# Paged index keys and DSA rows fetched by one indirect transfer per decoding request, and two key columns scored per weight load

### What does this kernel compute?

```python
# per layer and decoding request; page_table (8, 32), caches (n_phys = 320, 128, ...)
ki_all = concat([cache_dsa_idx_k[page_table].reshape(8, 4096, 64), ki], axis=1)
r  = relu(einsum('bthd,bld->bthl', qi, ki_all) * 64 ** -0.5)      # 8 heads x 64
sc = einsum('bthl,bth->btl', r, wi * 8 ** -0.5)
idx = lax.top_k(sc, 256)[1]                                        # exact; ties to the lower position
kv_sel = rows idx of cache_dsa_kv[page_table] (2 x 2 heads x 64) or of the new token
yb = softmax(qb . k_sel * 64 ** -0.5) . v_sel                      # 8 query heads, 2 kv heads
```

### Which lines change?

- A new stage at the start computes `block_of`: for each request and partition p the number of a block of 32 consecutive keys, four times the page's number plus the quarter p modulo 4. At the end of a layer the numbers move on to the next layer's part of the caches.
- `gather` fetches a request's whole index keys (128 partitions of 8 KB) or DSA rows (128 partitions of 32 KB) by one indirect transfer that GpSimd issues. Two semaphores for these live through the whole program; `all_landed` resets them at a stage's end.
- Partition p holds keys 32p to 32p+31. Two columns of keys, turned together, are now one weight load of 128 rows; the queries stand twice in a tile with zeros between, so one matmul gives 16 columns. The scores of requests alternate between two banks.
- The ranks of equal scores are summed along a partition first and over the partitions after.

```diff
@@ -117,12 +121,20 @@
...
         ptab = sb(ctx, "ptab", [1, DB * NPG], I32)
+        ptT = sb(ctx, "ptT", [NPG, DB], I32)
+        ptf = sb(ctx, "ptf", [NPG, DB])
+        fours = sb(ctx, "fours", [NPG, NPG, 4])
+        quarter = sb(ctx, "quarter", [P, 1], I32)
+        quart = sb(ctx, "quart", [P, 1])
+        blockf = sb(ctx, "blockf", [P, DB])
+        block_of = sb(ctx, "block_of", [P, DB], U32)
...
@@ -139,8 +151,11 @@
+                with nc.allow_non_contiguous_dma("256 page numbers, turned"):
+                    sp.dma_start(ptT[:, :], io["page_table"].rearrange("b n -> n b")).then_inc(S("init_t"), 16)
                 sp.wait_ge(S("init_x"), 32)
                 sp.wait_ge(S("init_c"), 48)
+                sp.wait_ge(S("init_t"), 16)
...
@@ -149,6 +164,52 @@
+
+        with stage() as c0:
+            block = c0.enter_context(nc.Block())
+
+            @block.gpsimd
+            def _(pool):
+                pool.iota(quarter[:, :], [[0, 1]], base=0, channel_multiplier=1).then_inc(S("bl_iota"), 1)
+
+            @block.vector
+            def _(dv):
+                tick = Tick(S("bl_tick"))
+                tick.on(dv.tensor_copy(fours[:, :, :], ident[0:NPG, 0:NPG].unsqueeze(2).to_broadcast([NPG, NPG, 4])))
+                tick.on(dv.tensor_copy(ptf[:, :], ptT[:, :]))
+                dv.wait_ge(tick.sem, tick.n)
+                dv.tensor_scalar(ptf[:, :], ptf[:, :], 0.0, float(NPHYS - 1), ALU.max, ALU.min).then_inc(S("bl_in"), 1)
+                dv.wait_ge(S("bl_iota"), 1)
+                tick.on(dv.tensor_scalar(quarter[:, :], quarter[:, :], 3, None, ALU.bitwise_and))
+                dv.wait_ge(tick.sem, tick.n)
+                tick.on(dv.tensor_copy(quart[:, :], quarter[:, :]))
+                dv.wait_ge(tick.sem, tick.n)
+                dv.wait_ge(S("bl_mm"), 1)
+                tick.on(dv.tensor_scalar(blockf[:, :], PS[:, 0, 0:DB], 4.0, quart[:, 0:1], ALU.mult, ALU.add))
+                dv.wait_ge(tick.sem, tick.n)
+                tick.on(dv.tensor_copy(block_of[:, :], blockf[:, :]))
+
+            @block.tensor
+            def _(pe):
+                pe.wait_ge(S("bl_in"), 1)
+                pe.matmul(PS[:, 0, 0:DB], fours[:, :, :].rearrange("g n a -> g (n a)"), ptf[:, :], start=True, stop=True) \
+                    .then_inc(S("bl_mm"), 1)
+
+        def gather(eng, dst, cache, b):
+
+            n = cache.shape[0] * cache.shape[1] * 4
+            src = cache.rearrange("l n (a k) d -> (l n a) (k d)", a=4) if len(cache.shape) == 4 else \
+                cache.rearrange("l n (a k) c v d -> (l n a) (k c v d)", a=4)
+            return eng.indirect_dma_start(out=dst, out_offset=None, in_=src,
+                                          in_offset=bass.IndirectOffsetOnAxis(ap=block_of[:, b:b + 1], axis=0),
+                                          bounds_check=n - 1, oob_is_err=False)
+
+        def all_landed(eng, n):
+
+            nums = sorted(s.num for s in landed.values())
+            for q in range(2):
+                eng.wait_ge(S(f"gathered{q}"), 16 * ((n + 1 - q) // 2))
+            eng.dma_reset(range(nums[0], nums[-1] + 1))
@@ -1114,7 +1175,7 @@
-            R = 6
+            R = 2
             NIG = NPG // IG
             NQ = DB * NG
             groups = [(b, g) for b in range(DB) for g in range(NIG)] + [(-1, 0)]
@@ -1122,10 +1183,10 @@
             E0 = B0 + STEPS
 
             def bg(c):
-                kp = [sb(c, f"kp{i}", [P, IG, DH]) for i in range(R)]
+                kp = [sb(c, f"kp{i}", [P, NPG, DH]) for i in range(R)]
                 kpT = sb(c, "kpT", [P, 512])
                 kne = sb(c, "kne", [P, DB, DH])
-                qT = sb(c, "qiTd", [P, DB, H])
+                qT = sb(c, "qiTd", [P, DB + 1, 2 * H])
-                tot = sb(c, "ixd_tot", [P, DB, NG])
-                tin = sb(c, "ixd_tin", [P, DB, NG])
+                tot = sb(c, "ixd_tot", [P, DB])
+                tin = sb(c, "ixd_tin", [P, DB])
                 tick = Tick(S("id_tick"))
-                numbers = []
@@ -1146,39 +1206,32 @@
+                        eng.wait_ge(S("id_zero"), 2)
                         with nc.allow_non_contiguous_dma("the decoding queries, turned"):
                             for e in range(2):
                                 for b in range(DB):
-                                    eng.dma_start(qT[64 * e:64 * e + 64, b, :],
+                                    eng.dma_start(qT[64 * e:64 * e + 64, b, e * H:(e + 1) * H],
                                                   z[l, b, QI:QI + W].rearrange("(h d) -> d h", d=DH)) \
                                         .then_inc(S("id_c"), 16)
-                        eng.wait_ge(S("id_zero"), 1)
                         eng.dma_start(kne[0:1, :, :], z[l, :, KI:KI + DH].rearrange("(o b) d -> o b d", o=1)) \
                             .then_inc(S("id_kn"), 16)
-                    if k < len(groups) - 1:
-                        b, g = groups[k]
-                        if k >= R:
-                            eng.wait_ge(S("id_turn"), k - R + 1)
-                        if k % 2 == 0:
-                            numbers[:] = pages(eng, k * IG, 2 * IG)
-                        for i, v in enumerate(numbers[k % 2 * IG:k % 2 * IG + IG]):
-                            eng.dma_start(kp[k % R][:, i, :], io["cache_dsa_idx_k"][l, v]).then_inc(S(f"id_k{k % R}"), 16)
 
                     if 0 <= G < len(groups):
                         b, g = groups[G]
                         eng.wait_ge(S("id_tout"), G + 1)
-                        if b >= 1 and g == 0:
-                            eng.wait_ge(S("id_sc"), 2 * b)
+                        if b >= 2 and g == 0:
+                            eng.wait_ge(S("id_sc"), b - 1)
                         if b < 0:
-                            eng.wait_ge(S("id_sc"), 2 * DB)
-                        for i in range(IG):
-                            s_ = slice(64 * (i % 2), 64 * (i % 2) + 64)
-
-                            q = (g * IG + i) // 2 * H
-                            ins = eng.matmul(PS[:, 5 + i % 2, q:q + H], kpT[s_, (i // 2) * P:(i // 2 + 1) * P],
-                                             qT[s_, b if b >= 0 else i, :], start=True, stop=True)
+                            eng.wait_ge(S("id_sc"), DB - 1)
+                        flat = qT[:, :, :].rearrange("p b e -> p (b e)")
+                        for i in range(0, IG, 2):
+                            q = (g * IG + i) * H
+                            w = qT[:, b, :] if b >= 0 else \
+                                flat[:, 2 * H * i:2 * H * i + 6 * H].rearrange("p (a e) -> p a e", a=2)[:, :, 0:H]
+                            ins = eng.matmul(PS[:, 5 + b % 2 if b >= 0 else 5, q:q + 2 * H],
+                                             kpT[:, (i // 2) * P:(i // 2 + 1) * P], w, start=True, stop=True)
                         ins.then_inc(S("id_mm"), 1)
@@ -1186,8 +1239,8 @@
                         if G == 0:
                             eng.wait_ge(S("id_c"), 16 * (2 + 3 * DB))
                         if b >= 0:
-                            eng.wait_ge(S(f"id_k{G % R}"), 16 * IG * (G // R + 1))
-                            src = kp[G % R]
+                            eng.wait_ge(S(f"gathered{b % R}"), 16 * (b // R + 1))
+                            src = kp[b % R][:, g * IG:(g + 1) * IG, :]
                         else:
@@ -1202,9 +1255,8 @@
                         eng.matmul(PS[:, 7, 0:DB], ones[:, :], c1[:, :], start=True, stop=True).then_inc(S("id_cnt"), 1)
                     if k == E0:
                         eng.wait_ge(S("id_e"), 1)
-                        ef = e_[:, :, :].rearrange("p b g -> p (b g)")
-                        eng.matmul(PS[:, 5, 0:NQ], tri[:, :], ef, start=True, stop=True)
-                        eng.matmul(PS[:, 6, 0:NQ], ones[:, :], ef, start=True, stop=True)
+                        eng.matmul(PS[:, 5, 0:DB], tri[:, :], tot[:, :], start=True, stop=True)
+                        eng.matmul(PS[:, 6, 0:DB], ones[:, :], tot[:, :], start=True, stop=True)
                         eng.matmul(PS[:, 7, 0:DB], ones[:, :], c1[:, :], start=True, stop=True).then_inc(S("id_pre"), 1)
@@ -1216,11 +1268,17 @@
                         eng.copy(kpT[:, :], PS[:, 4, :]).then_inc(S("id_tout"), 1)
 
                 def pool(eng, k):
+                    if k < DB:
+                        if k >= R:
+                            eng.wait_ge(S("id_turn"), NIG * (k - R + 1))
+                        gather(eng, kp[k % R][:, :, :].rearrange("p k d -> p (k d)"), io["cache_dsa_idx_k"], k) \
+                            .then_inc(S(f"gathered{k % R}"), 16)
                     if k == B0 - 1:
                         eng.wait_ge(S("id_rng"), 1)
                         eng.partition_all_reduce(hi[:, :], m1[:, :], P, RED.max).then_inc(S("id_red"), 1)
                         eng.wait_ge(S("id_rng"), 2)
                         eng.partition_all_reduce(lo[:, :], t_[:, :], P, RED.max).then_inc(S("id_red"), 1)
```

(91 more changed lines are left out.)

### What does the profiler show before the change?

One profiled execution on the slowest core, in us unless ns is written; L12 is line 12 of the kernel. 1 busy time (PEld: TensorE's weight loads), 2 busy tenths in 40 slices (PEclk: granted clock), 3 DMA queues, 4 the chain that ended last, 5 costly groups with the idle time before them and its releaser, 6 DMA issues. The chain is left out here.

```text
span 6638.2 us, 61628 instructions
## 1 busy us (share of the span) xinstructions
PE 5244.2 (79%) x20264; PEld 3206.1 (48%) x20264; DVE 2472.6 (37%) x5049; ACT 1068.4 (16%) x2064; POOL 62.7 (1%) x80
## 2 busy tenths in 40 slices
PE   8766759882697689999987667598825977899989
PEld 3343414661365656664344434146613656566644
DVE  0287441728741111113112874417287411111131
ACT  0011200025132210000010112000251322100000
POOL 0000000000000000000000000000000000000000
PEclk9867779855797579999997677798557975799999
DMA  3167560120013122101121675511200131221010
GB/s 106 49 203 256 170 199 25 20 51 1 13 39 86 51 64 83 38 19 58 38 82 48 205 257 165 189 36 20 49 4 13 32 90 54 64 83 38 19 65 31
DMA packets 505100, 517.02 MB, mean 78 GB/s; under 512 B 232157, under 2 KB 318750, under 8 KB 504696
## 3 DMA queue, kind: packets, MB, share of 16 engines
q1 hardware_dynamic: 431048, 510.89, 24.3%
q10 hardware_dynamic: 73728, 2.13, 0.6%
HBM read 492.84 MB, written 25.17 MB: 78 GB/s over the span
## 5 line engine op out<-in xcount | busy, mean ns | idle before, releaser
L1727 PE MATMUL PS<-xT,wg 128*128 128x344 f32 x2304 | 695.0, 455 | 14.7 <-DMA Y<-in_w_a_dram 14.7
L1727 PEld LDWEIGHTS PS<-xT,wg 128*128 128x128 f32 x2304 | 440.3, 191 | 245.2 <-DMA Y<-in_w_a_dram 14.9
L317 PE MATMUL PS<-pf_w,xT 128*128 128x512 f32 (+3 forms) x1152 | 426.2, 522 | 9.8 <-DMA pf_w<-in_w_in_dram 9.8
L317 PE MATMUL PS<-pi_w,xT 128*128 128x128 f32 (+7 forms) x1440 | 311.4, 370 | 12.0 <-DMA pi_w<-in_w_in_dram 12.0
L1569 DVE SCALAR_TENSOR_TENSOR cv<-uT,cwT,cv 128x1024 f32<-128x1024 f32 x240 | 307.7, 1282 | 6.1
L317 PEld LDWEIGHTS PS<-pf_w,xT 128*128 128x128 f32 (+1 forms) x1152 | 198.4, 198 | 218.9 <-issue 208.8
L894 PE MATMUL PS<-vga,Pda 128*8 128x512 f32 x768 | 139.2, 812 | 161.4 <-DMA vga<-in_cache_fox_kv_dram 157.4
L317 PE MATMUL PS<-pu_w,xT 128*128 128x512 f32 (+1 forms) x576 | 256.5, 604 | 11.1 <-DMA pu_w<-in_w_in_dram 11.1
L317 PEld LDWEIGHTS PS<-pi_w,xT 128*128 128x128 f32 (+1 forms) x1440 | 214.0, 198 | 90.6 <-issue 67.4
L1825 PE MATMUL PS<-wo,mT 128*128 128x512 f32 (+1 forms) x576 | 247.9, 592 | 4.3 <-PEq L111 4.3
L493 PE MATMUL PS<-kT,fx_qz 128*128 128x512 f32 (+3 forms) x384 | 216.8, 687 | 42.0 <-DVE fx_nc L554 42.0
(11 more groups left out here) (428 smaller groups left out, 7769.9 us busy)
## 6 DMA issues: line engine op xcount, KB each, us to landing
kga<-in_cache_fox_kv_dram SPq DMA_DIRECT2D x384, 256.0 KB, 3.3
vga<-in_cache_fox_kv_dram SPq DMA_DIRECT2D x384, 256.0 KB, 4.3
kgb<-in_cache_fox_kv_dram SPq DMA_DIRECT2D x128, 256.0 KB, 3.2
vgb<-in_cache_fox_kv_dram SPq DMA_DIRECT2D x128, 256.0 KB, 4.3
kvb<-in_cache_dsa_kv_dram SPq DMA_DIRECT2D x256, 128.0 KB
wg<-in_w_in_dram SPq DMA_DIRECT2D x10, 2048.0 KB, 8.0
kp<-in_cache_dsa_idx_k_dram SPq DMA_DIRECT2D x512, 32.0 KB, 1.7
kva<-in_cache_dsa_kv_dram SPq DMA_DIRECT2D x128, 128.0 KB
```

The lines of the kernel that those rows point to most:

```text
L317: ins = pe.matmul(PS[0:r, j % 4, 0:w], xT[:, k, cols(t)], wb[c % 2][:, k, 0:w], start=(k == 0), stop=(k == KT - 1))
L1727: ins = pe.matmul(PS[:, 2 * (j % 4), 0:TC], wg[q % 2][:, k, fs], xT[:, k, ts], start=(k == 0), stop=(k == KT - 1))
```

### What were the times without the change?

| what | before |
|---|---|
| time, median of 3 runs | 6617.61 us (6607.19 to 6625.59) |
| the profiled execution | 6640.18 us, its span 6638.2 us |
| TensorE matmul busy | 5244.2 us, 79% of the span |
| TensorE weight load busy | 3206.1 us, 48% |
| VectorE busy | 2472.6 us, 37% |
| ScalarE busy | 1068.4 us, 16% |
| GpSimd busy | 62.7 us, 1% |
| mean granted TensorE clock | 0.808 of full speed |
| moved by DMA | 517.02 MB in 505100 packets |

### Did it help?

The edit hardly moved the run time (-0.39%).

The changed kernel took 6599.24 us (median of 19 runs, 6581.79 to 6611.89) against 6625.55 us for the kernel before on the same chips (19 runs, 6604.98 to 6663.32). The ratio is 0.9961, 95% interval 0.995 to 0.9973: faster by 26 us, a quarter of the 115 us forecast and outside the range given. The profiled execution has a span of 6601.6 us, 36.6 us less than before, at a mean granted clock of 0.817.

A forecast was written before the change was run, and what follows sets the result against it. TensorE sets the pace: work bound in scoring, waiting for SyncE-issued rows under the convolution. 17 + 6 + 34 + 8 = 65 us a layer, 130 in two, less 15: 6617.6 - 115 = 6503, rounded to 6505 us, range 6440 to 6580.

The forecast's parts named there:

- Projections unchanged: Halvings and projections, which include stages gb and gc: predicted to stay as they were, with no term in the sum.
- Loads of the third and fourth request under the convolution: Attention under the convolution: waits of 76.9 us for these requests' rows; 34 of each layer's 38 us to be taken back.
- Queries under the convolution: Attention under the convolution: queries issued behind a whole request's pages; 8 of the 20 us a layer to be taken back.
- Scoring of the index keys: Index stage: 264 matmuls of 64 rows a layer become 132 of 128 rows, giving about 17 us a layer.
- waits for these keys: Index stage: waits for index keys, 61.4 us in all, mostly at the start; 6 us a layer to be taken back.
- New stage, resets and block numbers: Added work of the change, which no profile row prices: an allowance of 15 us against the gain.
- The way to the slower side: Gathers: 128 pieces busy few DMA engines or start late, rows need some 60 us; about 6730 us; slower 0.06.

### Why was the prediction wrong?

The kernel became 26 us faster (ratio 0.9961) and not 115. The main cause is that gathers issued at once, with nothing ahead of them, take the DMA engines from transfers that TensorE needs sooner. With the first gathers of two projections held until the stage's first weights had landed, and the second gather of each attention stage until its queries had, the kernel took 6512.18 us, 0.9841 of the kernel before. The changed kernel has 0.9961, so about 80 us of what the change is worth were lost there. By stage, in both layers, the projections cost 70 us that were put at nothing, the attention under the convolution gave 26 us and not 84, and the index stage gave 95 us and not 46.

- **Projections unchanged: this step failed.** The prediction said "halvings and projections stay". Two projections, the stages gb and gc, carry the attention of decoding requests in their background. Before, SyncE issued the weights first and the pages after, 32 of them over 19 us. The change moved the loads to another queue, which does not wait for the weights, and two gathers of 4.2 MB each start within 2 us of the weights. The last piece of weights landed 25.9 us after its issue instead of at most 6.8, and when TensorE resumed it had a granted clock of 0.52 in its first 10 us in gb and 0.50 in gc. gb grew from 135.6 to 154.9 us, gc from 139.3 to 150.6 (second layer: 21.7 and 17.7 us more). That is 70 us in both layers, for which the sum had no term. 57 us of it are waits for the weights (80.9 us for 23.9 before). The rest goes with the granted clock, and is not sure to be the change's: with the merged matmuls alone, where nothing in gc was changed, gc took 143.5 us at 0.79, and before it took 139.3 and 132.8 us at 0.81 and 0.85. With only the second gather held, half the bytes stood in the way and gb took 144.1 us; with the first held too, 134.4.
- **Loads of the third and fourth request under the convolution, 34 us a layer expected: mis-sized.** The prediction took a load as 40 us, by the 105 GB/s of a 40 us window. That window held more than the load. The timeline has the number: the pages were issued in 19.3 us and landed 21.3 us after the first issue, with a wait of 19.9. It also took some 20 us of TensorE's own work to lie above the load, and there are about 2. A buffer comes free only when its request's last matmul is done; that one stands behind the scores of the following request, and the request that needs the buffer comes next. A gather lands after 13.3 us and leaves a wait of 11.3, so both requests together gave back 76.9 - 44.7 = 32 us in two layers, 16 a layer.
- **Queries under the convolution, 8 us a layer expected: 2 came.** The queries are no longer issued behind 32 pages, as the prediction had it, but they are behind two gathers in flight. SyncE took 25.19 us to issue eight small transfers, and TensorE waited 18.0 us instead of 20.0. With the second gather held the wait is 8.6 us at the most and the stage 219 us for 229. Some of what these two steps gave went elsewhere: 16 and 2 us a layer, and the stage became 13 us shorter.
- **Scoring of the index keys, 17 us a layer expected, and waits for these keys, 6: the sum was too small and its reason wrong.** The stage gained 48 us a layer. With the gathers alone it gained 17, with the merged matmuls alone 9.6. The waits for keys, 30.7 us a layer, left 15.4 us of waiting for the queries, so they gave 15 us and not 6. The prediction priced the merged load by a mean and held it cheaper. At the same clock of 0.50 the scoring of eight key columns takes 1.89 us merged and 1.72 us in halves, so the merging as such costs. What pays is the granted clock: with 64-row scoring and gathered keys it stays at 0.50 (1.2 GHz) to the end of the scoring, with the merged form and the keys at hand it is 0.94 over the last 40 us, close to 2.4 GHz. The foreground's own matmuls fell from 100.5 to 80.3 us a layer, though nothing in them changed. With merged matmuls and the pages of before the clock began to rise too (0.71), but SyncE issued pages for 164.5 us as ever (167.7 before), TensorE turned the last keys 4 us behind the last issue, and the gain stayed at 9.6 us. What in the merged form lets the clock rise was not tried apart: 128 rows, 16 columns or fewer records.
- **New stage, resets and block numbers, 15 us allowed: 11.5 us at the start.** About 7 us of it are a wait for GpSimd's iota, which began at 25.47 us while the matmul it is added to was done before 19 us. What the resets cost was not measured apart.
- **The way to the slower side did not come.** It was that a gather of 128 pieces uses few DMA engines. It moves 4.2 MB in 13.2 us at the least, and two together with a stage's weights moved 424 GB/s at a DMA share of 0.99. The harm came from the opposite: the gather is so strong that it starves others.

That half the bytes in flight made about half of the weights' added delay (16.2 us to land with one gather beside them, 25.9 with two, at most 6.8 with none) fits what the Trainium skill states in "Trainium Kernel Development and Optimization", Key Constraints: transfers issued by SyncE, ScalarE and GpSimd all run on the same 16 DMA engines and interleave. The slow queries fit what the Trainium skill states in "DMA: Bandwidth & Descriptors", Queues, rings and completion order: an engine takes turns between queues by whole packets. With the weights let through first and both gathers in flight, 124 packets of 29 KB went out beside 65 small ones in the 8 us from the issue of the queries; the trace agrees with taking turns in so far as the small packets went beside the large ones and not ahead of them.

### What carries over to other kernels?

When a load moves from a queue that also carries the stage's first weights to one of its own, the order between them is gone, and a transfer that needed 19 us of issue now arrives as one burst; give it an explicit wait for whatever TensorE needs sooner, small strided transfers included. Size a load by the timeline, from its first issue to the instruction that it releases, and not by the GB/s of a window, and look how much work stands between the buffer's release and its next use. A stage with several bounds pays only when the last of them goes: the gathered index keys gave 17 us a layer, the merged matmuls 9.6 us, both together 48 us a layer.

### What did the runs show of the hardware?

- Transfers of 1 KB in elements of 4 bytes land 2.3 us after their issue alone. In gc they landed after 4.6 to 6.5 us when issued with one gather in flight and after 15.9 to 17.3 us with two; under the convolution after up to 12.7 us with one and 22.9 us with two, and there SyncE was also held up in issuing them, under two gathers up to 14.3 us for one.
- Weight loads of 64 rows in the two halves of the array overlap: 528 records of 318 ns on average, 168 us added up, lay in 76.5 us of busy time. In matmuls, 16 such records took 1.72 us and eight of 128 rows 1.89 us at the same granted clock. The Trainium skill states in "TensorEngine Tiling (Array Packing)", Key Properties, that different tiles can execute weight loads and matmuls in parallel, and this case's trace agrees.
- TensorE was busy for 40.00 of 40 us over 120 us and was granted 0.50 all the while, with scoring in 64-row pieces; with 128-row pieces the same stage reached 0.94. In this case a busy share of 100% did not tell the level of the clock.
- An indirect transfer of 128 pieces of 32 KB takes GpSimd 1.0 us to issue and lands 13.2 us later at the least, 4.2 MB; one of 128 pieces of 8 KB lands after 5.6 us at the least.
